# A hybrid decoder layer with 32 experts: the last two experts interleaved, the last one's second layer by output halves

## What was changed

The last two experts are interleaved: layer one of expert 30, layer one of expert 31, layer two of expert 30, layer two of expert 31; their pieces are loaded in that order. The last layer two is made by output halves: first all rows of `w2` for columns 0 to 511 into one bank, then for columns 512 to 1023 into another, each again as pairs, now of 256 columns. The last put is of full height: the half's results lie in partitions 0 to 63 and 64 to 127 of `yS_late` with zeros beside them, and one product of 128 rows serves a tile and a half. The first half is put, squared and multiplied by the norm's weights ahead of the last pieces of `w2`. The spares' pieces are those of the 21st expert; `x` is added to the sums there too (before: at the 26th). The norm's weights come as one row and are spread over the partitions by two TensorE products at experts 22 and 23, in place of a broadcast load of 512 KB at the end.

```diff
-LOOPED = NE // TURN - 1
+LOOPED = NE // TURN - 2
 SPARE_PIECE = LOOPED * TURN * PIECES
+
+LAST_TWO = (NE - 2) * PIECES
+LAST_ORDER = [(NE - 2 + n // W1, n % W1) for n in range(2 * W1)] + [(NE - 2 + n // W2, W1 + n % W2) for n in range(2 * W2)]
+GFIN_AT = (LOOPED * TURN + 2, LOOPED * TURN + 3)
+GFIN_BEHIND = GFIN_AT[0] * PIECES + RING_PLACES // 2
+HALF = 256
...
-        gfin = place[1][:, 0, :]
-        results, final_dump = place[2][:, 0:TT, :], place[3][:, 0:TT, :]
+        acts_late = spares[0][:, 0, 0:512]
+        yS_late = [spares[0][:, h, 512:1024] for h in range(2)]
+        aT_late = acts_late.rearrange("p (q h c) -> p q h c", q=4, h=2)
+        selWT_late = spares[0][:, 1, 0:2 * P].rearrange("p (t n) -> p t n", t=TT)
+        gfin = spares[0][:, 2, :]
+        gfin_row, ones_row = spares[1][0:1, 0, :], spares[1][0:1, 1, 0:P]
+        results, final_dump = spares[1][:, 2:2 + TT, :], spares[0][:, 3, :].rearrange("p (h n) -> p h n", h=2)
...
+        def late_turn(r, e, j):
+
+            return piece_turn(r, LOOPED, LAST_TWO + LAST_ORDER.index((e, j)) - SPARE_PIECE)
+
+        def for_experts(eng, r, expert, last_two):
 
             with eng.Fori(0, LOOPED) as m:
                 for q in range(TURN):
                     expert(r, m, q)
-            for q in range(NE - LOOPED * TURN):
+            for q in range(NE - 2 - LOOPED * TURN):
                 expert(r, LOOPED + q // TURN, q % TURN)
+            last_two(r)
...
-                sp.dma_start(gfin, norm_final.partition_broadcast(P)).then_inc(loaded, 16)
+            def load_row(r):
+
+                sp.wait_ge(place_used[RING_PLACES + 1], r + 1)
+                sp.dma_start(gfin_row, norm_final.rearrange("(a n) -> a n", a=1)).then_inc(gfin_in, 16)
...
+            def load_last_two(r):
+
+                for e, j in LAST_ORDER[:-W2]:
+                    b, used = late_turn(r, e, j)
+                    sp.wait_ge(place_used[b], used)
+                    load(e, j, b)
+
+                def load_chunk(j, h, rows_, loaded):
+
+                    b, used = late_turn(r, NE - 1, W1 + j)
+                    if h == 0:
+                        sp.wait_ge(place_used[b], used)
+                    src = w_exp_out[0, NE - 1][FF // 2 * j:FF // 2 * (j + 1), :].rearrange("(p q) n -> p q n", q=4)
+                    cut = slice(512 * h, 512 * (h + 1))
+                    sp.dma_start(place[b][:, rows_, cut], src[:, rows_, cut]).then_inc(loaded, 16)
+
+                for j in range(W2):
+                    load_chunk(j, 0, slice(0, 4), place_in[late_turn(r, NE - 1, W1 + j)[0]])
+                load_chunk(0, 1, slice(0, 4), late_in[0])
+                for n in range(2):
+                    load_chunk(1, 1, slice(2 * n, 2 * n + 2), late_in[1 + n])
...
-            for c in range(RING_PLACES, NE * PIECES - (LOOPED - 1) * TURN * PIECES):
+            for c in range(RING_PLACES, LAST_TWO - (LOOPED - 1) * TURN * PIECES):
+                if (LOOPED - 1) * TURN * PIECES + c == GFIN_BEHIND:
+                    load_row(0)
                 if not is_spare(LOOPED - 1, c):
                     load_piece(0, LOOPED - 1, c)
+            load_last_two(0)
...
+            def last_two(r):
+
+                n = r * NE + NE - 2
+                sigmoid(n, acts)
+                keep_gathered(n + 2)
+                keep_turned(n, TURNS, aT)
+                sigmoid(n + 1, acts_late)
+                keep_chosen(n, selWT, selWT_ready)
+                keep_turned(n + 1, GATE, aT_late)
+                keep_chosen(n + 1, selWT_late, selWT_late_ready)
+                if isinstance(r, int):
+                    warm(ACT.Sqrt)
+                b, used = late_turn(r, NE - 2, PIECES - 1)
+                act.wait_ge(place_used[b], used + 1)
+                act.activation(yS, bank[RESULT][:, :], ACT.Copy).then_inc(yS_ready, 1)
+                act.wait_ge(chunk_done, r + 1)
+                act.activation(yS_late[0][0:CAP, 0:HALF], bank[LINEAR][0:CAP, 0:HALF], ACT.Copy).then_inc(yS_late_ready, 1)
+                if isinstance(r, int):
+                    for t in range(TT):
+                        act.wait_ge(put_early, t + 1)
+                        act.activation(final_dump[:, t, :], sums[:, t, 0, :], ACT.Square,
+                                       accum_out=ss[:, t, 0:1]).then_inc(early_sq, 1)
+                b, used = late_turn(r, NE - 1, PIECES - 1)
+                act.wait_ge(place_used[b], used + 1)
+                act.activation(yS_late[1][0:CAP, 0:HALF], bank[GATE][0:CAP, 0:HALF], ACT.Copy).then_inc(yS_late_ready, 1)
 
             def first_tokens(r):
                 keep_gathered(r * NE + 1)
...
-                    act.wait_ge(final_sq, 2 * t + 2)
-                    act.wait_ge(final_var, t + 1)
+                def root(t):
+
+                    act.wait_ge(final_sq, t + 1)
+                    act.wait_ge(final_var, 2 if rounds else 1)
...
+                    for t in range(TT):
+                        if t:
+                            act.wait_ge(final_sq, t)
+                        act.activation(final_dump, sums[:, t, :, :], ACT.Square, accum_out=ss[:, t, 1:2]).then_inc(final_sq, 1)
+                    for t in range(TT):
+                        root(t)
+                else:
...
+                        act.activation(final_dump[:, t, :], sums[:, t, 1, :], ACT.Square,
+                                       accum_out=ss[:, t, 1:2]).then_inc(final_sq, 1)
...
+            def keep_scaled(t, h, kept):
+
+                cut = slice(512 * h, 512 * (h + 1))
+                dve.tensor_tensor(results[:, t, cut], sums[:, t, h, :], gfin[:, cut], ALU.mult).then_inc(kept, 1)
...
+                activate(n + 1, e + 1, late_turn(r, e + 1, W1 - 1), acts_late)
+                dve.wait_ge(selT_done, n + 1)
+                select_weighted(e + 1)
+                dve.wait_ge(yS_late_ready, r * 6 + 2)
+                dve.wait_ge(chunk_done, r + 1)
+                dve.tensor_copy(yS_late[0][CAP:P, HALF:512], bank[LINEAR][CAP:P, 0:HALF]).then_inc(yS_late_ready, 1)
+                if isinstance(r, int):
+                    for t in range(TT):
+                        dve.wait_ge(early_sq, t + 1)
+                        if t == 0:
+                            dve.wait_ge(gfin_kept, 2)
+                        keep_scaled(t, 0, early_kept)
+                b, used = late_turn(r, e + 1, PIECES - 1)
...
+                dve.tensor_copy(yS_late[1][CAP:P, HALF:512], bank[GATE][CAP:P, 0:HALF]).then_inc(yS_late_ready, 1)
+                if isinstance(r, int):
...
+                def scale_half(t, j):
+
+                    cut = slice(UW * j, UW * (j + 1))
+                    dve.tensor_scalar(results[:, t, cut], results[:, t, cut], rstd[:, t, 0:1], None,
+                                      ALU.mult).then_inc(final_ready, 1)
...
+                def reciprocal(t):
+
                     dve.wait_ge(final_std, t + 1)
...
                     dve.wait_ge(final_rstd, t + 1)
...
+                else:
+                    dve.wait_ge(early_kept, 2)
+                    for t in range(TT):
+                        reciprocal(t)
+                        if t == 0:
+                            scale_half(0, 0)
+                        dve.wait_ge(final_sq, t + 1)
+                        dve.scalar_tensor_tensor(out=results[:, t, UW:D], in0=sums[:, t, 1, :], scalar=rstd[:, t, 0:1],
+                                                 in1=gfin[:, UW:D], op0=ALU.mult, op1=ALU.mult).then_inc(final_ready, 1)
...
+            def expert(r, m, q):
...
+                if isinstance(r, int) and isinstance(e, int) and e == LOOPED * TURN:
+                    add_tokens()
...
+                turn_acts(acts, TURNS)
+                if isinstance(e, int) and e in GFIN_AT:
+                    h = GFIN_AT.index(e)
+                    pe.wait_ge(ones_row_ready, r + 1)
+                    pe.wait_ge(gfin_in, r * 16 + 16)
+                    mm(bank[RESULT][:, :], ones_row, gfin_row[:, 512 * h:512 * (h + 1)], start=True, stop=True).then_inc(gfin_turned, 1)
+                    pe.wait_ge(gfin_kept, r * 2 + (h + 1))
...
+            def last_two(r):
+
+                e = NE - 2
...
+                layer_one(n, lambda j: late_turn(r, e, j))
...
+                put(n)
+                turn_gathered(n + 2, RESULT)
+                pe.wait_ge(act_ready, n + 1)
+                turn_acts(acts, TURNS)
+                add_biases(r, n + 1)
+                pe.wait_ge(gotT_ready, (n + 2) * 2)
+                add_late_bias(r, n)
+                layer_one(n + 1, lambda j: late_turn(r, e + 1, j))
+
+                pe.wait_ge(aT_ready, n + 1)
+                layer_two(0, *late_turn(r, e, W1))
+                turn_weighted(r, n)
+                pe.wait_ge(act_ready, n + 2)
+                turn_acts(acts_late, GATE)
+                pe.wait_ge(pick_out_ready, n + 2)
+                add_half_bias(LINEAR, 0)
+                pe.wait_ge(selWT_ready, n + 2)
```

(185 more changed lines are left out.)

149 lines of the change are left out of this document (34 added, 115 removed).

## What the kernel has to compute

```python
def expert_step(acc, p):
    w1, b1, w2, b2, ce = p
    u = t @ w1 + b1                                  # w1: 1024 x 2048
    g = jnp.minimum(u[:, :D_FF], SWIGLU_LIMIT)
    lin = jnp.clip(u[:, D_FF:], -SWIGLU_LIMIT, SWIGLU_LIMIT)
    a = g * jax.nn.sigmoid(SWIGLU_ALPHA * g) * (lin + 1)
    y = a @ w2 + b2                                  # w2: 1024 x 1024
    return acc + ce[:, None] * y, None               # ce: this expert's weight for each token, top 4 of 32
out, _ = lax.scan(expert_step, zeros_like(t), (w_exp_in, b_exp_in, w_exp_out, b_exp_out, combine.T))
x = x + out
return rmsnorm(x, norm_final)
```

## Baseline

| | before |
|---|---|
| median of three runs | 1325.38 us |
| profiled execution: own time / span in the trace | 1324.43 us / 1322.5 us |
| TensorE (PE) busy | 1291.5 us, 98% of the span |
| VectorE (DVE) / ScalarE (ACT) busy | 411.8 us / 322.4 us |
| HBM read | 473.42 MB |
| DMA from 430 us to 1200 us of the span | 430 to 431 GB/s in every stretch looked at |

### Its profile

How to read it: one execution, slowest core, us unless ns; L and a number is a source line. 1 busy time by engine, 2 the same in 40 slices (tenths; PEclk the granted TensorE clock), 3 DMA queues, 4 the chain that set the end, 5 groups by cost and what they waited for, 6 DMA issues and landing times.

```text
span 1322.5 us, 15133 instructions
## 1 busy us (share of the span) xinstructions
PE 1291.5 (98%) x6183; PEld 661.0 (50%) x6183; DVE 411.8 (31%) x736; ACT 322.4 (24%) x499; POOL 32.3 (2%) x42
## 2 busy tenths in 40 slices
PE   9999999999999999999999999999999999999997
PEld 9888888888886333333333333333333333333332
DVE  6765675545655121112111121111121111112112
ACT  5665455645443010101110010100011010001012
POOL 4000000000102000000000000000000000000000
PEclk9999999999999999999999999999999999999999
DMA  9554553636589999999999999999999999999996
GB/s 330 193 185 147 177 186 128 230 127 247 188 328 429 430 431 430 431 432 431 432 430 432 431 432 432 431 431 432 431 432 430 432 432 431 430 430 431 429 431 271
DMA packets 68031, 475.12 MB, mean 359 GB/s; under 512 B 7505, under 2 KB 9617, under 8 KB 43409
## 3 DMA queue, kind: packets, MB, share of 16 engines
q1 hardware_dynamic: 65840, 473.28, 86.2%
q10 hardware_dynamic: 2144, 1.21, 0.3%
HBM read 473.42 MB, written 1.05 MB: 359 GB/s over the span
## 4 chain that ended last, share of the span: by engine, by line
PE 79%; DMA 19%; DVE 0%; issue 0%; ACT 0%; SPq 0%; DVEq 0%; ACTq 0%
PE bank L1760 40%; DMA place<-in_w_exp_in 19%; PE bank L1569 18%; PE bank L1548 5%; PE bank L1878 4%; PE bank L1549 2%; PE bank L1556 1%; PE bank L1843 1%; PE bank L1773 1%; PE bank L1783 1%; PE bank L1761 1%; PE bank L1819 1%; PE bank L1692 1%; PE bank L1711 1%; PE bank L1520 0%; DMA ring<-in_w_in 0%
## 5 line engine op out<-in xcount | busy, mean ns | idle before, releaser
L1760 PE MATMUL bank<-place,fxqT 128*64 128x512 f32 x1520 | 677.3, 596 | 20.1 <-DMA place<-in_w_exp_in 19.1
L1761 PE MATMUL bank<-place,fxqT 128*64 128x512 f32 x1520 | 677.6, 596 | 0.0
L1760 PEld LDWEIGHTS bank<-place,fxqT 128*64 128x64 f32 x1520 | 198.4, 137 | 428.5 <-issue 389.0
L1761 PEld LDWEIGHTS bank<-place,fxqT 128*64 128x64 f32 x1520 | 198.4, 137 | 0.0
L1024 DVE TENSOR_TENSOR w_lo<-ring,w_hi 128x2048 fp32r<-128x2048 f32 x63 | 145.1, 2303 | 78.4 <-ACT w_hi L689 78.2
L689 ACT ACTIVATE w_hi<-ring 128x2048 fp32r<-128x2048 f32 x63 | 120.8, 1917 | 128.8 <-PE bank L1569 117.4
L1368 DVE TENSOR_SCALAR bank<-bank 128x512 f32<-128x512 f32 x32 | 22.4, 700 | 391.1 <-PE bank L1761 391.1
L1569 PE MATMUL bank<-w_hi,h_cat 128*128 128x512 f32 x448 | 141.1, 391 | 0.0
L933 ACT ACTIVATE fxqT<-bank 128x512 f32<-128x512 f32 x32 | 19.1, 597 | 413.6 <-DVE bank L1368 413.6
L1569 PEld LDWEIGHTS bank<-w_hi,h_cat 128*128 128x128 f32 x448 | 84.1, 188 | 17.4
L1359 DVE TENSOR_TENSOR fxqT<-bank,g_rows 128x256 f32<-128x256 f32 x64 | 24.2, 420 | 216.0 <-PE bank L1773 216.0
(11 more groups left out here) (291 smaller groups left out, 1071.0 us busy)
## 6 DMA issues: line engine op xcount, KB each, us to landing
place<-in_w_exp_in SPq DMA_DIRECT2D x125, 2048.0 KB, 36.7
place<-in_w_exp_out SPq DMA_DIRECT2D x63, 2048.0 KB, 37.4
ring<-in_w_in SPq DMA_DIRECT2D x19, 2048.0 KB, 7.6
ring<-in_w_branch SPq DMA_DIRECT2D x6, 2048.0 KB, 7.6
ring<-in_w_mem_kv SPq DMA_DIRECT2D x4, 2048.0 KB, 7.7
ring<-in_w_out SPq DMA_DIRECT2D x2, 2048.0 KB, 11.1
spare<-in_w_exp_in SPq DMA_DIRECT2D x2, 2048.0 KB, 12.1
ring<-in_w_in SPq DMA_DIRECT2D x2, 1024.0 KB, 7.6
```

Of the source, the lines that this page charges most:

```text
L1760: mm(o[0:CAP, :], lhsT, low, start=start, stop=stop)
L1761: return mm(o[CAP:P, :], lhsT, high, start=start, stop=stop)
```

## Expected

The prediction took the weight stream to set the pace through most experts, then TensorE and a chain to the stores to set the end; 2.4 us added and 1.8 saved gave +0.6, so 1326.0 us, range 1323.4 to 1328.6.

## Measured

Change in run time: +0.27%.

| | before | after |
|---|---|---|
| median (11 runs each) | 1325.06 us | 1328.69 us |
| lowest to highest | 1324.43 to 1325.70 | 1328.25 to 1329.32 |
| ratio, 95% interval | | 1.0027 (1.0020 to 1.0035) |
| profiled execution: own time / span | 1324.43 / 1322.5 us | 1328.69 / 1326.7 us |

A forecast was written before the change was run, and what follows sets the result against it.

The forecast's parts named there:

- four pieces still to land: At 1294.11 us, the chain's last wait for weights, four pieces were still to land; the last weights were estimated at about 1309.
- The sum: Whole kernel: 2.4 us added to the end of layer two, 1.8 saved in the tail, +0.6 us, near nothing: 1326.0.
- The stretch in which it was to run without a gap: TensorE from the last wait at 1294.11 to the copy of the last result at 1311.82: 17.7 us without a gap.
- The early put of full height: Ahead of the last piece: the first half's two products of full height cost about 1.8 us; four took 3.63.
- The rest of the growth: End of layer two: extra half biases and a transposed copy's wait, with the put making 2.4 us added, to 1314.2.
- The step that failed first: Weight stream up to the last wait: bytes and order nearly unchanged; moved spares, added tokens, two small products lie in slack.
- The tail's first part: From the last copy's start to the last store: 7.2 us becomes about 5.4, with squares and scalings done early.
- The step that failed second: From the last store's issue to the end: 3.5 us, as in the kernel before.
- Pairs of 256 columns: Layer-two products: not half the time of 512, four chunks 1 us more each; with a delayed copy 1330; slower 0.18.
- VectorE's early scaling: Ahead of the last copy: the scaling delays that copy, part of the strongest way to slower, 1330 us; slower 0.18.
- TensorE's 2.94 in place of 2.4: TensorE to the end of layer two: 2.4 us added by the full-height put, extra half biases and a transposed copy's wait.
- the chain's −2.04 in place of −1.8: Tail behind layer two, from the copy to the last store: shortened from 7.2 to about 5.4 us, saving 1.8.

## Afterwards

### Why the prediction was wrong

The prediction said no change within 0.2%, at 1326.0 us with a range of 1323.4 to 1328.6; measured were 1328.69 us, slower by 0.27%.

The main cause of the outcome is that TensorE is the limit from the last wait for weights to the last product, and that the change gives it more to do there: 20.62 us in place of 17.68, 2.94 more, of which the shorter chain to the last store's issue gives back only 2.04. With the early put of the first output half left out, the kernel took 1326.42 us, 1.70 over the kernel before in place of 3.63; with it moved behind the last products, 1327.36 us, 2.64 over.

Two more terms, which the prediction had put at nothing, make up the rest: the stream of weights lost 1.28 us more, and from the last store's issue to the end it took 1.63 us longer. The first comes with the twelve experts written out behind the loop in place of seven: that alone, with everything else as before, made the kernel before take 1326.49 us in place of 1325.05, and with the spares moved as well 1326.88 in place of 1324.72. The cause of the second is only in part known.

Point by point:

- That TensorE and not the landing of the last pieces sets the end was right: the last two loads landed at 1309.56 and 1310.84 us, and their products began at 1314.49 and 1315.41. (Of the "four pieces still to land" behind the last wait, three were to land, before and after; the fourth is the one waited for. The sum does not use the number.) The stretch in which it was to run without a gap measured 20.47 us busy of 20.62. The early put of full height, sized at about 1.8 us from four products of 3.63 us, took 1.91. The rest of the growth, sized at 0.6, was 1.03: transposes and biases of both last experts now stand between the two layer-two pieces of expert 30, behind the landing, for 2.2 us; before, 1.2 us of such work lay there.
- The step that failed first: "Up to there the change leaves the stream's bytes and the order of the last twelve pieces nearly as long; moving the spares, the added tokens and two small products lies where the stream gives time back." The bytes were as many, and TensorE did catch up. But the last awaited piece landed at 1295.84 us in place of 1294.11, of which 1.28 us were lost behind 884 us. Not the spares' place but the longer written-out code costs, as the kernel before showed with that code alone (1326.49 us in place of 1325.05). A code fetch of 16 KB passed the DMA engines every 26 to 31 us behind the loop, and at the third and the eleventh the last of a piece's 16 shares fell back by 1.4 us; before, there was no eleventh. That one and the same engine is held up each time is argued.
- The tail's first part was sized well: 7.25 us became 5.21, sized 5.4. The step that failed second: the 3.5 us from the last issue to the end were taken over unchanged. It was 3.42 us and became 5.05; in the other kernels with the new end it was 4.3 to 4.8, in those with the old one 3.3 to 3.9. With two of the four stores left out it was 4.4, no less than the 4.34 of the kernel with four stores and the early put behind the last products, so queueing behind the earlier stores isn't shown. What differs is that the last two stores are issued 0.03 us apart in place of 0.66, with which some 0.7 us go; the rest of the cause stays open.
- Pairs of 256 columns, which the prediction named as the strongest way to slower, were a wrong fear: they started 0.215 us apart, half of the 0.43 us of 512. VectorE's early scaling did not delay the last copy either: it was through at 1316.01 us, the copy began at 1316.49.

So the mechanism of the sum was right and two of its terms were missing: +1.28 for the stream and +1.63 for the stores, with TensorE's 2.94 in place of 2.4 and the chain's −2.04 in place of −1.8. That makes +3.8 us, where the medians say +3.6.

### What to carry to other kernels

Work ahead of the last load is free only while the engine waits there: look for the wait first, and where the engine is full (20.47 of 20.62 us), what is made early is paid in full, here 1.91 us against a copy of 0.44 us that it could have covered. Where weights stream at full rate, code written out behind a loop shares their engines: count the instruction packets before and after and look at the landing of the last share of a piece, as mean bandwidth shows nothing. A shorter chain ahead of the stores does not shorten the stores: price the time from the last issue to the end by itself. Here it was 3.3 to 3.9 us with the last two stores 0.66 us apart and 4.3 to 5.1 with them issued together.

### What the hardware showed that was not expected

A code fetch of 16 KB is a 128th of a weight piece of 2 MB, whose step is 4.85 us; yet the last engine, and with it every later piece, came 1.4 us later behind some of them, and at every one the mean of the 16 engines' shares moved by 4.94 to 5.01 us in place of 4.86. The packet itself took about 0.9 us, a weight packet of the same size 0.61. Fetches came only where experts were written out: between 800 and 958 us, in the loop, there were none. The Trainium skill ("Advanced Engine Details and Errata", section ISA Cache) gives TensorE a code cache of 128 KB with lines of 16 KB or 256 instructions; by that rule, as an estimate, the loop of five experts with some 1,260 of 2,048 instructions stays in, and eight lines take turns. The trace agrees with the size of a line: packets of 16,384 bytes every 26 to 31 us, and between two of them, up to 1290 us, 119 to 127 products, as many weight loads and 6 to 9 semaphore instructions on TensorE. Two lines of this size would not have held the loop, which ran without a fetch.

TensorE's granted clock fell once during the experts of the kernel after, from 1.00 to 0.50, the lower of its two levels, behind a wait of 0.79 us for VectorE at the second of the two products that spread the norm's weights (windows view; the clock is the third number from the end):

```profile
1078.00:1080.00 2.00, 1.96 (x8) 0.71 (x6) 0.01 (x1) 0.60 (x1) 0.00 (x0) 1.00 1.09 467
1080.00:1082.00 2.00, 1.26 (x5) 0.78 (x7) 1.13 (x3) 0.00 (x0) 0.00 (x0) 0.90 0.99 426
1082.00:1084.00 2.00, 2.00 (x6) 0.47 (x4) 0.00 (x0) 0.00 (x0) 0.00 (x0) 0.50 0.98 418
1084.00:1086.00 2.00, 2.00 (x10) 0.59 (x8) 0.00 (x0) 0.00 (x0) 0.00 (x0) 0.74 1.01 434
```

Pairs of products started 0.85 us apart there in place of 0.43, for four pairs. The like wait one expert earlier left the clock at 1.00 in this execution; in that of the kernel without two of its stores, with the same code there, the clock fell behind both. It cost the end nothing: TensorE had caught up with the stream by 1207 us.
